# Other starting addresses for the buffers of the split weights in a two-block transformer kernel

### Which function is being tuned?

```python
def swiglu(x, w_gate, w_up, w_down):
    return (jax.nn.silu(x @ w_gate) * (x @ w_up)) @ w_down

def first_block(...):
        h = swiglu(rms_norm(x, ffn1_pre_norm[l]), ffn1_w_gate[l], ffn1_w_up[l], ffn1_w_down[l])
        x = x + 0.5 * rms_norm(h, ffn1_post_norm[l])
        u = rms_norm(x, mix_pre_norm[l])
        nsa_q, nsa_kv, nsa_g, dn_qkv, dn_a, dn_b, dn_z, mem_q = split_cols(u @ w_in[l], IN_SPLITS)
        ...
        gates = jax.nn.sigmoid(u @ w_branch_gate[l]).reshape(b, s, N_BRANCH, d)
        ...
        x = x + rms_norm(merged @ w_out[l], mix_post_norm[l])
        h = swiglu(rms_norm(x, ffn2_pre_norm[l]), ffn2_w_gate[l], ffn2_w_up[l], ffn2_w_down[l])
        x = x + 0.5 * rms_norm(h, ffn2_post_norm[l])

def second_block(...):
    for l in range(DEPTH_2):
        ...
        proj = h @ w_in[l]
        ...
        x = x + g1[:, None, :] * (mixed @ w_out[l])
        ...
        x = x + g2[:, None, :] * hierarchical_moe(h2, ...)
    return rms_norm_2(x, final_norm_g)
```

### What was edited?

The eight buffers of the split weights are declared in another order, and 8 floats (32 bytes) stand ahead of the first and ahead of the fifth. `whi0`, `whi3`, `wlo0` and `wlo2` then begin 32 bytes behind a multiple of 128, `whi1`, `wlo1`, `whi2` and `wlo3` 64 bytes behind one. `xT` and `hf`, declared behind them, come to stand 64 bytes behind a multiple; the input's parts `hhi` and `hlo` stay at 32, and all that comes after `zero` keeps its address.

```diff
         raw = [sb(f"raw{i}", [P, TILE]) for i in range(RAW)]
-        splits = ExitStack()
-        whi = [sb(f"whi{i}", [P, TILE], F32R, splits) for i in range(AHEAD)]
-        wlo = [sb(f"wlo{i}", [P, TILE], F32R, splits) for i in range(AHEAD)]
-        splits.close()
-        over_splits = [sb(f"over_splits{i}", [P, TILE]) for i in range(2 * AHEAD)]
+        whi, wlo, over_splits = {}, {}, []
+        for n, (high, i) in enumerate([(True, 0), (True, 3), (False, 0), (False, 2), (True, 1), (False, 1), (True, 2), (False, 3)]):
+            if n in (0, 4):
+                sb(f"before_split{n}", [P, 8])
+            one_split = ExitStack()
+            (whi if high else wlo)[i] = sb(f"{'whi' if high else 'wlo'}{i}", [P, TILE], F32R, one_split)
+            one_split.close()
+            over_splits.append((i + (0 if high else AHEAD), sb(f"over_splits{n}", [P, TILE])))
+        over_splits = [t for _, t in sorted(over_splits, key=lambda t: t[0])]
         xT = sb("xT", [P, DC, T])
         hf = sb("hf", [P, DC, T])
-        sb("apart", [P, 8])
+        sb("apart", [P, 24])
         hhi = sb("hhi", [P, DC, T], F32R)
         hlo = sb("hlo", [P, DC, T], F32R)
...
-        zero = sb("zero", [P, 112], BF16)
+        zero = sb("zero", [P, 48], BF16)
```

### What does the profiler show before the change?

One profiled execution on the slowest core, in us unless ns is written; L12 is line 12 of the kernel. 1 busy time (PEld: TensorE's weight loads), 2 busy tenths in 40 slices (PEclk: granted clock), 3 DMA queues, 4 the chain that ended last, 5 costly groups with the idle time before them and its releaser, 6 DMA issues.

```text
span 1527.1 us, 26920 instructions
## 1 busy us (share of the span) xinstructions
PE 1407.8 (92%) x10545; PEld 1139.5 (75%) x10560; DVE 905.8 (59%) x1607; ACT 577.4 (38%) x916; POOL 4.3 (0%) x10
## 2 busy tenths in 40 slices
PE   9999999989979998999999999997778999998876
PEld 7999999979978897999989899432217989542223
DVE  6898877684445576888888986210016997411002
ACT  5544446522455645444445154221115244321101
POOL 0000000000000000000000000000000000000000
PEclk8999999999999999999999999999999999999998
DMA  8998854412523344988975559999997849999995
GB/s 320 393 369 318 315 182 154 151 55 98 206 70 105 118 165 152 346 316 313 316 250 212 216 206 373 376 409 409 409 409 270 294 133 368 356 409 409 409 409 234
DMA packets 115852, 420.87 MB, mean 276 GB/s; under 512 B 12961, under 2 KB 13105, under 8 KB 115617
## 3 DMA queue, kind: packets, MB, share of 16 engines
q1 hardware_dynamic: 114624, 414.19, 72.3%
q0 software_dynamic: 1120, 5.20, 1.0%
HBM read 416.71 MB, written 2.62 MB: 275 GB/s over the span
## 4 chain that ended last, share of the span: by engine, by line
PE 68%; DMA 13%; DVE 6%; SPq 6%; ACT 4%; issue 2%; DVEq 0%; ACTq 0%
PE work L949 28%; PE acc L949 12%; PE work L984 7%; SPq L767 6%; PE work L1040 4%; DMA over_splits<-wstream_d 4%; PE work L1591 3%; DMA raw<-wstream_d 2%; DMA c_act<-wstream_d 2%; PE work L909 2%; DVE wlo L2135 1%; DMA tables<-wstream_d 1%; DMA over_vpad<-wstream_d 1%; DMA ln_squares<-wstream_d 1%; DMA over_end<-wstream_d 1%
## 5 line engine op out<-in xcount | busy, mean ns | idle before, releaser
L2135 DVE TENSOR_TENSOR wlo<-raw,whi 128x1024 fp32r<-128x1024 f32 x264 | 320.6, 1222 | 148.2 <-ACT whi L1681 147.6
L1681 ACT ACTIVATE whi<-raw 128x1024 fp32r<-128x1024 f32 x264 | 277.3, 1057 | 257.8 <-PE work L949 176.3
L949 PE MATMUL work<-hhi,whi 128*128 128x256 f32 x1024 | 289.3, 283 | 2.4 <-DVE hlo L2163 1.4
L949 PE MATMUL work<-hlo,whi 128*128 128x256 f32 x1024 | 287.4, 281 | 0.0
L949 PE MATMUL work<-hhi,wlo 128*128 128x256 f32 x1024 | 287.4, 281 | 0.0
L949 PEld LDWEIGHTS work<-hhi,whi 128*128 128x128 f32 x1024 | 194.0, 189 | 4.9 <-DVE wlo L2135 2.5
L949 PEld LDWEIGHTS work<-hlo,whi 128*128 128x128 f32 x1024 | 194.1, 190 | 0.1
L949 PEld LDWEIGHTS work<-hhi,wlo 128*128 128x128 f32 x1024 | 194.1, 190 | 0.0
L2906 DVE TENSOR_TENSOR pair_b<-work,pair_a 128x256 f32<-128x256 f32 x16 | 6.8, 424 | 207.0 <-ACT pair_a L2088 207.0
L2246 DVE SCALAR_TENSOR_TENSOR ada_tiles<-ada_tiles,c_act 128x1024 f32<-128x1024 f32 x96 | 116.2, 1218 | 2.0 <-DMA ada_tiles<-ada_d 1.9
L984 PE MATMUL work<-hf,raw 128*128 128x256 f32 x512 | 111.5, 379 | 0.0
(11 more groups left out here) (502 smaller groups left out, 2640.8 us busy)
## 6 DMA issues: line engine op xcount, KB each, us to landing
raw<-wstream_d SPq DMA_DIRECT2D x364, 512.0 KB, 5.1
ada_tiles<-ada_d SPq DMA_DIRECT2D x96, 512.0 KB, 5.6
over_splits<-wstream_d SPq DMA_DIRECT2D x80, 512.0 KB, 15.1
over_select<-wstream_d SPq DMA_DIRECT2D x48, 512.0 KB, 14.5
tables<-wstream_d SPq DMA_DIRECT2D x34, 512.0 KB, 15.0
over_end<-wstream_d SPq DMA_DIRECT2D x24, 512.0 KB, 14.4
spare_d<-wstream_d SPq DMA_DIRECT2D x20, 512.0 KB, 13.9
over_pool<-wstream_d SPq DMA_DIRECT2D x20, 512.0 KB, 15.2
```

Of the source, the lines that this page charges most:

```text
L949: mm = pe.matmul(out, a, b, start=(start and k == 0), stop=(stop and k == n - 1), skip_group_check=skip)
L1681: act.activation(whi[n % AHEAD][:], tiles[SLOT[SPLITS[n]]][:], ACT.Copy).then_inc(s("hi_done"), 1)
L2135: dve.tensor_tensor(wlo[n % AHEAD][:], tiles[SLOT[SPLITS[n]]][:], whi[n % AHEAD][:].bitcast(F32), ALU.subtract).then_inc(s("lo_done"), 1)
```

### How fast was the old version?

| | |
|---|---|
| median of 3 runs | 1536.43 us (1534.83 to 1544.24) |
| the profiled execution | 1528.8 us, span 1527.1 us |
| PE busy | 1407.8 us, 92% of the span |
| PEld (weight loads) busy | 1139.5 us, 75% |
| DVE (VectorE) busy | 905.8 us, 59% |
| ACT (ScalarE) busy | 577.4 us, 38% |
| mean granted TensorE clock | 0.971 |
| chain that ended last | PE 68%, DMA 13%, DVE 6%, SPq 6%, ACT 4% |
| matmuls of split weights with hhi or hlo as input | 3 x (1024 + 288 + 192) = 4,512 |
| the same with ahi or alo | 3 x 352 = 1,056 |

### Faster or slower?

Slower: a run takes 0.97% more time than it did.

The changed kernel takes 1553.26 us (median of 13 runs, 1546.44 to 1555.71); the kernel before, measured beside it, took 1538.41 us (13 runs, 1528.71 to 1545.33). The ratio is 1.0097 with a 95% interval of 1.0071 to 1.0122: slower by 14.9 us.

A forecast was written before the change was run, and what follows sets the result against it. The prediction took TensorE to be the bound in the projections and feed-forward blocks. It charged 3.5 ns to 2,780 matmuls, 9.7 us, kept 6 us after possible wins, and forecast 1542 us, range 1514 to 1570.

The forecast's parts named there:

- TensorE is the bound in these stages, and only the length of accesses can change.: Projections and feed-forward: TensorE busy all 80.00 us between 80 and 160 us; the change can act only through access time.
- The copy and the subtraction of the weight halves stay as they are.: The operations writing the weight halves, 1057 and 1222 ns, have some slack; nothing was expected from them.
- A 32-byte start costs 3 to 4 ns a matmul, on either side.: Split matmuls: a start 32 bytes off seems to cost 3 to 4 ns each, for weights as for input.
- The half of the weights at 64 pays nothing, and part of it may win.: Split matmuls: weights at 64 cost nothing; some may win a little where weights and input stand 32 bytes apart reversed.
- The half at 32: Split matmuls with weights at 32: about 3.5 ns more each, 2,780 matmuls, 9.7 us.
- The sum.: Whole kernel: 9.7 us of cost, of which 6 us kept after possible wins, giving 1542 us; within 1% had chance 0.45.
- On the slower side: Roughly 2,250 matmuls with weights and input both at 32 collide, 12 ns each, 27 us, 1563 us; slower by over 1% 0.30.
- On the faster side: New spacings bring 117.1 ns down to 113.3 over 4,500 matmuls, saving 17 us, 1519 us; faster by over 1% 0.25.

### Why the direction was right and the size too small

The main cause: the change moves what TensorE reads, weights and input, to other starting addresses, and with these addresses it needs longer for each matmul. In the steady part of the two feed-forward loops, where it is busy without a gap at a granted clock of 1.00, 2,304 matmuls take 274.78 us in place of 266.77, 3.5 ns more each; estimated from the starts in the whole trace, the 5,568 matmuls of split weights with these inputs take 15.7 us more; the kernel takes 14.9 us more.

Two of the shifts cost time, each by itself. One is the weights' start within 128 bytes: all weights at 32, with the inputs of these matmuls at their old addresses, cost 8.1 us in the same stretch (1.0102 of the kernel before as a whole, 1.0062 to 1.0143). The other is that the pads move the input's parts `hhi` and `hlo` 128 bytes further on: with them and the tables behind them moved and the weights untouched it cost 4.0 us (1.0064, 1.0034 to 1.0093), with the tables alone nothing (0.9982). The two do not add up. With the weights put back to multiples of 128 and the rest of the change kept, 4.1 of the 8.0 us stayed, so in the change itself the weights' starts bring about half.

- **TensorE is the bound in these stages, and only the length of accesses can change.** Right: PE is busy for 80.00 of 80 us before and after, and does 673 matmuls where it did 693.
- **The copy and the subtraction of the weight halves stay as they are.** Right: 1057 and 1222 ns before, 1059 and 1222 after, although they write to the new starts.
- **A 32-byte start costs 3 to 4 ns a matmul, on either side.** This was read from 113.3 ns in the down tiles (input at 64) against 117.1 in a gate tile (input at 32). That reading fails. With only the order of the buffers changed, down tiles ran at 113.3 ns in one loop and at 117.9 in the other with the same operands, so the difference is not a fixed price of the input's start. Where all weights share one start, the gate and up tiles go with the distance from weights to input: 116.7 to 117.9 ns at 32 bytes, whether weights and input stand at 0 and 32 or at 64 and 96, and 118.8 to 120.0 where both start at the same offset or the input 32 bytes lower. This rests on one pair that was moved together and is not the whole rule: in the change a tile with `whi` at 64 and `wlo` at 32 took 122.1 to 123.3 ns and one with the two reversed 117.5 to 117.9.
- **The half of the weights at 64 pays nothing, and part of it may win.** This is the step that made the sum too small. With all weights at 64 (and `hhi`, `hlo` where the change has them) gate and up took 120.0 ns against 116.9 and the down tiles 119.6 against 113.3; instead of 0 it is 3 ns on the one and 6 on the other. The half at 32 was put at 3.5 ns; all weights at 32 measured 1.9 to 2.9 more in gate and up, 4.2 to 4.6 in down.
- **The sum.** 9.7 us for half of the matmuls less 4 for those that might win forecast 1542 us, some 6 us more; measured were 14.9 us more, 1553.26 us. The direction and the mechanism, a longer interval between matmuls on the path, were right. That 3.5 ns comes back as the mean over all matmuls of the loops is luck: the price came from a reading that fails, and it was charged to half of them only. Nor is the cost even: over the whole trace it is estimated at 2.1 to 2.5 ns where `hhi` or `hlo` is the input and 4.3 in the down tiles.
- **The rivals.** On the slower side, weights and input at the same offset were to collide for 12 ns. No run shows that price: it was 118.8 ns with the input 128 bytes further on, 119.8 with it at its old place, 1.9 to 2.9 ns above 116.9. On the faster side, the gate and up tiles were to come down to 113.3 ns; the lowest in the change is 117.5.
- **What the forecast didn't see: the pads also move the main input's two parts by 128 bytes.** Most of the 4.0 us that this took by itself lies in the down tiles, which don't read those parts. With all weights at 32 the same 128 bytes took the loops from 274.86 us down to 272.95. The order of the buffers (0.9977) and the place of the tables (0.9982) cost nothing in the kernel's time.

Another rival is that VectorE and ScalarE, which write the weights' halves meanwhile, hold TensorE up. The traces speak against it: in the second loop, by the starts in the timeline, down matmuls lay 113.6 ns apart while only VectorE was at work and 113.3 while only ScalarE was, and after the change 117.9 and 118.0. The loads into SBUF ran throughout (a DMA share of 0.92 before and 0.91 after, between 80 and 160 us), so a part of theirs is not excluded.

Open is why the 128 bytes matter at all, what sets which of its two levels a down tile runs at, and why the two halves of a pair count differently.

### What carries over to other kernels?

In this kernel, where TensorE works without a gap and loads new weights for every matmul, the addresses of weights and input were worth several per cent of the interval (113.3 to 123.3 ns), so a buffer moved for another reason can cost 1%. Look at both operands' starts together, not at either alone, and at everything that a pad pushes along; put each shift back by itself, since two of them need not add up. Measure it as the distance between starts in a steady stretch at one granted clock: there differences of 0.00 to 9.6 us stood apart cleanly, where runs of one kernel spread over 17 us.

### What was not expected of the hardware?

- With only the order of the buffers changed, the same down tiles, with the same operands in one execution, ran at 113.3 ns a matmul in one loop and at 117.9 in another, and stayed at a level for a whole loop or nearly so. Two kernels with the main input 128 bytes further on and the weights at multiples of 128 showed only 117.9 in the steady part.
- With that input moved by a whole 128 bytes the down tiles went from 113.3 to 117.9 ns although they don't read it. This is seen in one trace of each of the two kernels, and their medians (1.0064 and 1.0094) go the same way.
- The traces show steady levels of 113.3 to 123.3 ns at a granted clock of 1.00, with a weight load for every matmul of 256 columns. The Trainium skill, TensorE: Matmul & The Clock Gate, section "Wait — 56ns, not 53.3ns?", gives a gap of the column count over 2.4 GHz plus about 2.5 ns at the full clock; as an estimate from that page, 109.2 ns for 256 columns. All levels measured here lie above this estimate, by 4 to 14 ns that vary with the addresses.
